# A chunked linear recurrence rearranged: the triangular inverse applied from the right to b and to the queries' b scores

**Trace summary.** The page is one execution under the profiler, slowest core; times in us unless marked ns, Lnnn a source line. Parts: engine busy times, 40 slices in busy tenths (PEclk is TensorE's granted clock), DMA queues, the critical chain, the costliest instruction groups (busy, mean ns, idle before and its releaser), DMA issues.

```text
span 2917.6 us, 56415 instructions
## 1 busy us (share of the span) xinstructions
PE 2663.8 (91%) x24182; PEld 1779.7 (61%) x24182; DVE 1366.9 (47%) x1878; ACT 983.7 (34%) x1705; POOL 189.3 (6%) x195
## 2 busy tenths in 40 slices
PE   8999999999999999999999998899999989766666
PEld 6877877878878878875433333344778865332222
DVE  5776566877866567643100001423777773000001
ACT  4435655444446555531200100202555542000000
POOL 0102000000002000000000000002333310000000
PEclk9999999999999999999999999999999999987787
DMA  8764335776763347642899999822100017999997
GB/s 304 274 258 161 127 131 210 302 267 244 297 236 135 125 166 286 229 176 107 346 421 421 421 421 421 328 81 101 42 11 17 11 47 282 421 421 421 421 419 323
DMA packets 103997, 716.99 MB, mean 246 GB/s; under 512 B 11949, under 2 KB 14381, under 8 KB 19801
## 3 DMA queue, kind: packets, MB, share of 16 engines
q1 hardware_dynamic: 93016, 663.75, 57.8%
q10 hardware_dynamic: 10752, 49.81, 4.5%
HBM read 711.65 MB, written 1.86 MB: 245 GB/s over the span
## 4 chain that ended last, share of the span: by engine, by line
PE 61%; DMA 20%; DVE 10%; ACT 6%; issue 2%; SPq 0%; ACTq 0%; DVEq 0%
DMA weight_ring<-in_stream 20%; PE banks L2130 9%; PE banks L667 7%; PE banks L669 6%; PE banks L668 6%; PE banks L1960 3%; PE banks L2495 3%; PE banks L1103 3%; PE banks L1105 2%; PE banks L1104 2%; PE banks L2539 2%; ACT front L1371 2%; PE banks L1263 1%; PE banks L2935 1%; PE banks L2021 1%
## 5 line engine op out<-in xcount | busy, mean ns | idle before, releaser
L2130 PE MATMUL banks<-weight_ring,scratch 128*32 128x256 f32 (+1 forms) x4256 | 560.3, 507 | 148.6 <-DMA weight_ring<-in_stream 147.0
L2130 PEld LDWEIGHTS banks<-weight_ring,scratch 128*32 128x32 f32 (+1 forms) x4256 | 183.1, 129 | 505.9 <-DMA weight_ring<-in_stream 258.7
L664 DVE TENSOR_TENSOR split_high<-weight_ring,split_high 128x1024 fp32r<-128x1024 f32 x198 | 242.5, 1238 | 124.0 <-ACT split_high L659 121.8
L659 ACT CAST split_high<-weight_ring 128x1024 fp32r<-128x1024 f32 x198 | 206.8, 1052 | 272.8 <-PE banks L669 199.3
L2281 DVE TENSOR_TENSOR scratch<-scratch,banks 128x512 f32<-128x512 f32 (+1 forms) x32 | 17.8, 555 | 561.5 <-PE banks L2130 561.5
L1463 DVE TENSOR_TENSOR split_high<-weight_ring,split_high 128x1024 fp32r<-128x1024 f32 x128 | 160.2, 1262 | 160.9 <-ACT split_high L1356 160.8
L667 PE MATMUL banks<-split_high,features_low 128*128 128x512 f32 x480 | 189.9, 396 | 0.2 <-DVE resid L700 0.2
L669 PE MATMUL banks<-split_high,features_high 128*128 128x512 f32 x480 | 187.1, 390 | 0.0
L668 PE MATMUL banks<-split_high,features_high 128*128 128x512 f32 x480 | 186.8, 389 | 0.0
L1356 ACT CAST split_high<-weight_ring 128x1024 fp32r<-128x1024 f32 x128 | 133.0, 1049 | 150.1 <-PE banks L1105 144.2
L2190 ACT ACTIVATE scratch<-banks 128x512 f32<-128x512 f32 (+1 forms) x32 | 15.7, 491 | 477.7 <-PE banks L2130 477.7
(11 more groups left out here) (448 smaller groups left out, 4870.2 us busy)
## 6 DMA issues: line engine op xcount, KB each, us to landing
weight_ring<-in_stream SPq DMA_DIRECT2D x628, 1024.0 KB, 9.8
scratch<-in_kept ACTq DMA_DIRECT2D x24, 1024.0 KB, 7.6
scratch<-in_pair_rows ACTq DMA_DIRECT2D x8, 448.0 KB, 3.7
scratch<-in_kept ACTq DMA_DIRECT2D x6, 512.0 KB, 5.5
scratch<-in_lora ACTq DMA_DIRECT2D x2, 1536.0 KB, 9.3
front<-in_gain_rows ACTq DMA_DIRECT2D x5, 512.0 KB, 3.7
bias<-bias_rows SPq DMA_DIRECT2D x1, 2304.0 KB
scratch<-in_routing ACTq DMA_DIRECT2D x1, 1040.5 KB, 4.9
```

Source lines behind the costliest of these rows:

```text
L659: act.copy(split[i % 4][0], source(i)).then_inc(*self.rounded.up())
L664: dve.tensor_tensor(lo, source(i), hi.bitcast(F32), ALU.subtract).then_inc(*self.rest.up())
L2130: last = pe.matmul(self.psum[q * M:(q + 1) * M, (GATE, UP, DOWN)[part], 0:W], left, w[j][:, q * W:(q + 1) * W], start=(k == 0), stop=(k == ...
```

**Timings so far.**

| | us |
|---|---|
| device time, median of 3 (2920.44 to 2925.3) | 2923.95 |
| span of the profiled execution | 2917.6 |
| PE busy in the span | 2663.8 (91%) |
| DVE busy in the span | 1366.9 (47%) |
| ACT busy in the span | 983.7 (34%) |
| loop of the recurrence, about | 2060 to 2385 |

**Computes.**

```python
def wkv_scan(r, decay, k, v, a_vec, b_vec, s0, reverse):
    def step(s, inp):
        r_t, w_t, k_t, v_t, a_t, b_t = inp
        sa = jnp.einsum('bhvk,bhk->bhv', s, a_t)
        s = s * w_t[:, :, None, :] + sa[..., None] * b_t[:, :, None, :] + v_t[..., None] * k_t[:, :, None, :]
        return s, jnp.einsum('bhvk,bhk->bhv', s, r_t)
    xs = tuple(jnp.swapaxes(t, 0, 1) for t in (r, decay, k, v, a_vec, b_vec))
    s_final, ys = lax.scan(step, s0, xs, reverse=reverse)
    return jnp.swapaxes(ys, 0, 1), s_final
...
yc_d, s_ctx = wkv_scan(r_c, dec_c, k_c, vh_c, -kk_c, kk_c * a_c, s0, reverse)
yx_d, _ = wkv_scan(r_x, dec_x, k_x, vh_x, -kk_x, kk_x * a_x, s_ctx, reverse)
```

**Modification.** The scores of a against b and k come in one product (`scores_a`), those of b against a and r in another (`scores_b`), with the inverse of the other triangle. X now multiplies b (the natural layout, all four tiles) and, for the two tiles of x, the masked b scores of the queries (`qr`). From the result come the state matrix and the queries' part of it (`mth`), and corrections that are added once to the keys and to the masked weights of the values (`kl` on TensorE, `add_keys_inside` on VectorE); `kv` and `y_inside` then need one product each in place of two, and `lak_values`, `mt` and `ht` go. The order on every engine is changed to fit.

```diff
-            def scores_ab(u):
-                for n, (lhs, rhs) in enumerate(((BT, AT), (AT, BT))):
-                    for t in range(4):
-                        for h, c in quads:
-                            last = pe.matmul(self.psum[half(c), F[h ^ c], n * 256 + t * HD:n * 256 + (t + 1) * HD],
-                                             lhs[half(h), at_], rhs[half(h), at_], start=True, stop=True)
-            def lak_values(u):
-                pe.wait_ge(lak_masked.sem, u + 1)
-                for t in range(4):
-                    for h, c in quads:
-                        last = pe.matmul(self.psum[half(c), F[2], t * P + h * HD:t * P + (h + 1) * HD],
-                                         LakT[half(c), h ^ c, t, :], self.v[half(c), t, i * P + h * HD:i * P + (h + 1) * HD],
...
+            def scores_a(u):
+                pe.wait_ge(k_saved.sem, u + 1)
+                for t in range(4):
                     for h, c in quads:
+                        out = self.psum[half(c), F[h ^ c], :].rearrange("p (n x) -> p n x", n=2)[:, :, t * HD:(t + 1) * HD]
+                        last = pe.matmul(out, AT[half(h), at_], BKT[half(h), :, at_], start=True, stop=True)
...
-            def gw(u):
+            def qr(u):
                 pe.wait_ge(x_placed.sem, 5 * u + 5)
...
-                        last = pe.matmul(self.psum[half(g ^ c), BB + g, cols(t)], X[d][half(c), g, t, :],
-                                         AW[u % 3][half(c), :, t, h * HD:(h + 1) * HD], start=True, stop=True)
+                        out = self.psum[half(g ^ c), BB + g, t * HD:(t + 1) * HD]
+                        moving = Bt[n][half(c), t * P + h * HD:t * P + (h + 1) * HD]
+                        if t < 2:
+                            out = pair(out, out.offset + 256)
+                            moving = pair(moving, Lr[d][half(c), g, 2 + t, :].offset)
+                        last = pe.matmul(out, X[d][half(c), g, t, :], moving, start=True, stop=True)
...
+            def mth(u):
+                pe.wait_ge(qr_saved.sem, u + 1)
                 for t in range(4):
                     for h, c in quads:
+                        out = self.psum[half(h), BB + c, t * HD:(t + 1) * HD]
+                        if t < 2:
+                            out = pair(out, out.offset + 256)
+                        last = pe.matmul(out, At[n][half(c), t * P + h * HD:t * P + (h + 1) * HD], qr_of(c, h ^ c, t),
+                                         start=True, stop=True)
+            def kl(u):
+                pe.wait_ge(qr_saved.sem, u + 1)
...
+                        if t < 2:
+                            out = self.psum[half(c), bank, t * P + h * HD:t * P + (h + 1) * HD]
+                            out = pair(out, out.offset + 256 + g * P + t * HD - t * P - h * HD)
+                        else:
+                            out = self.psum[half(c), Y, t * P + h * HD:t * P + (h + 1) * HD]
+                        last = pe.matmul(out, Lak[u % 2][half(c), g, t, :], qr_of(c, g, t), start=True, stop=True)
...
             def kv(u):
+                pe.wait_ge(k_added.sem, u + 1)
+                pe.wait_ge(ht_saved.sem, u + 1)
...
-                    for h, c in quads:
-                        last = pe.matmul(self.psum[half(h), BB + c, blk(t)],
-                                         Bt[n][half(c), t * P + h * HD:t * P + (h + 1) * HD], GW[half(c), h ^ c, t, HD:P],
             def y_inside(u):
-                    for h, c in quads:
-                        pe.matmul(self.psum[half(c), Y, t * P + h * HD:t * P + (h + 1) * HD], Lr[d][half(c), h ^ c, 2 + t, :],
-                                  GW[half(c), h ^ c, t, HD:P], start=False, stop=False, skip_group_check=True)
...
             def begin_x(u):
-                dve.wait_ge(lab_saved.sem, u + 1)
+                dve.wait_ge(scored_a.sem, u + 1)
...
+            def add_keys_inside(u):
+                dve.wait_ge(kl_ready.sem, u + 1)
+                dve.tensor_tensor(Kt[n][:, 0:256], self.psum[:, bank, 0:256], Kt[n][:, 0:256], ALU.add)
+                dve.tensor_tensor(Kt[n][:, 256:512], self.psum[:, Y, 256:512], Kt[n][:, 256:512], ALU.add)
+                inside = Lr[d][:, :, 0:2, :]
+                dve.tensor_tensor(inside, self.psum[:, bank, 256:512].rearrange("p (g t c) -> p g t c", g=2, t=2), inside, ALU.add)\
+                    .then_inc(*k_added.up())
...
                 if b is not None:
                     save_mt(b)
                     save_ht(b)
+                if l is not None:
+                    place(l, 2)
+                    turn_x(l, 3)
+                if b is not None:
+                    add_keys_inside(b)
```

More of the change, by code:

```diff
@@ L2741, in rwkv_scan @@
         bb, t1, nk = (self.resid[:, 2048 + i * U:2048 + (i + 1) * U] for i in range(3))
-        AT, BT, LakT = th_w, th_a, groups(Pex)
+        AT, BT = th_w, th_a
         rkr, bon = take(2 * P), self.resid[:, 3584:3840]
-        a0 = at[0]
         At = [take(U) for _ in range(3)]
-        W = take(U)
-        AW = [A[:, a0 + n * U:a0 + (6 - n) * U].rearrange("p (n x) -> p n x", n=2)[:, :, 0:U].rearrange("p n (t c) -> p n t c", t=4)
-              for n in range(3)]
+        Lak = [take(U)]
         Kt, Bt, RT, X = ([take(n) for _ in range(2)] for n in (U, U, SEQ, U))
         rt_at = at[0] - 2 * U - 2 * SEQ
+        BKT = A[:, 16832:16832 + 2 * 2048].rearrange("p (n x) -> p n x", n=2)[:, :, 0:U]
         ART = [A[:, 16320:16320 + 2 * (n - 16320)].rearrange("p (n x) -> p n x", n=2)[:, :, 0:SEQ] for n in (rt_at, rt_at + SEQ)]
@@ L2753, in rwkv_scan @@
         HT = take(SEQ)
+        kah = take(P)
         assert at[0] <= 26592
         at[0] = 26592
-        Lr = [take(U) for _ in range(2)]
-        Kt.append(A[:, self.MOD:self.MOD + U])
-        Bt.append(A[:, self.MOD + U:self.MOD + 2 * U])
+        Kt.append(take(U))
+        Bt.append(take(U))
+        Lr = [A[:, self.MOD + U:self.MOD + 2 * U], A[:, self.MOD:self.MOD + U]]
         ZX = take(2 * U)
@@ L2761, in rwkv_scan @@
         XT = ZX[:, U:2 * U].rearrange("p (g t c) -> p g t c", g=2, t=4)
-        GW = take(2 * U).rearrange("p (h t c) -> p h t c", h=2, t=4)
+        QR = take(6 * P).rearrange("p (g x) -> p g x", g=2)
         MT = take(U).rearrange("p (c t k) -> p c t k", c=2, t=4)
         Sbd = tiles(take(4 * P), 4)
-        assert at[0] == 30688
-        kah = take(P)
+        Lak.append(take(U))
         Lab = [take(U) for _ in range(2)]
@@ L2769, in rwkv_scan @@
         assert at[0] <= 33800, at[0]
-        Lr, Lab = ([groups(x) for x in y] for y in (Lr, Lab))
+        Lr, Lab, Lak = ([groups(x) for x in y] for y in (Lr, Lab, Lak))
         X = [x.rearrange("p (t g c) -> p g t c", t=4, g=2) for x in X]
@@ L2813, in blk, with pair @@
             return slice(t * HD, (t + 1) * HD)
+        def pair(x, second):
+            return bass.AP(x.tensor, x.offset, [list(x.ap[0]), [second - x.offset, 2], [1, HD]])
         def spread(m):
@@ L2850, in sums @@
                 pe.wait_ge(w_tanh.sem, u + 1)
-                if u >= 2:
-                    pe.wait_ge(lakv_saved.sem, u - 1)
-                pe.matmul(self.psum[:, F[2], :], incl_sum[d], th_w, start=True, stop=True).then_inc(*sums_incl.up())
+                pe.matmul(self.psum[:, F[0], :], incl_sum[d], th_w, start=True, stop=True).then_inc(*sums_incl.up())
                 pe.wait_ge(a_added.sem, u + 1)
@@ L2860, in turn @@
                 if b == 0:
-                    pe.wait_ge(rt_ready.sem, u + 1)
                     if u < units - 1:
                         pe.wait_ge(pc_ready.sem, u + 2)
+                        pe.wait_ge(sums_excl.sem, u + 2)
                     else:
                         pe.wait_ge(lr_masked.sem, u)
-                        pe.wait_ge(lakv_saved.sem, u)
-                elif b == 2 and u < units - 1:
-                    pe.wait_ge(sums_excl.sem, u + 2)
+                elif b == 2:
+                    pe.wait_ge(r_saved.sem, u + 1)
                 src, made, done = ((At, at_ready, turned_a), (Bt, bt_ready, turned_b), (Kt, kt_ready, turned_k))[b]
@@ new lines, in scores_b @@
+            def scores_b(u):
+                d = u % 2
+                pe.wait_ge(lak_masked.sem, u + 1)
+                for t in range(4):
+                    for h, c in quads:
+                        at_ = slice(t * P + c * HD, t * P + c * HD + HD)
+                        out = self.psum[half(c), F[h ^ c], t * HD:(t + 1) * HD]
+                        if t < 2:
+                            pe.matmul(pair(out, out.offset + 384), BT[half(h), at_], ART[d][half(h), :, at_], start=True, stop=True)
+                        else:
+                            pe.matmul(out, BT[half(h), at_], AT[half(h), at_], start=True, stop=True)
+                for t in range(2):
+                    for h, c in quads:
+                        at_ = slice(t * P + c * HD, t * P + c * HD + HD)
```

(167 more changed lines are left out.)

96 lines of the change are left out of this document (43 added, 53 removed).

**Forecast.** TensorE was taken to bound the recurrence. Of 18 us saved in its matmuls over 16 units, 5 us were given back to the new wait at kv, for 2911 us, range 2896 to 2930.

**Outcome.** Change in run time: +1.7%.

| | before | after |
|---|---|---|
| device time, median, us | 2922.3 | 2971.66 |
| ratio, 95% interval | | 1.0171 [1.0157, 1.0186] |
| span of the profiled execution, us | 2917.6 | 2970.2 |
| PE records in the span | 24182 | 22646 |
| mean pass of the recurrence, us (13 full passes) | 21.88 | 25.87 |

The account below looks back on a forecast made before the run.

Parts of the forecast that it names:

- TensorE bounds the recurrence: In the recurrence TensorE is busy 28.4 to 28.5 of 30 us at full clock, so time saved should reach the end undivided.
- The saving of matmul time, 1.1 us a unit: Changed products on TensorE go from 6.9 to 5.8 us a unit, saving 18 us over 16 units.
- VectorE's three additions to keys and masked weights at 0.42 us each: Between kl and kv, three 128x256 additions on VectorE cost 1.3 us a unit, behind a placing and three transposes.
- TensorE may stand at kv for a few tenths of a microsecond: TensorE's new wait at kv for VectorE's additions; 5 us of the 18 saved were given back for it.
- The wait of 2.3 us that the start of the inverse loses: The start of the inverse no longer waits 2.3 us for ScalarE's copy of the scores.
- The rival: VectorE, some 18 us busy per unit, sets the loop; 2 us per pass at kv, 32 us, 2938 us; slower 0.15.

**Why the prediction was wrong.**

The prediction was 18 us saved on TensorE, 5 us given back at a wait, 2911 us; measured were 2971.66 us.

- TensorE bounds the recurrence: right, and the reason why its stalls went undivided into the time. It was busy for 20.6 of the 21.9 us of a pass before.
- The saving of matmul time, 1.1 us a unit: right in its sum, too small as a whole. Read at full clock, the products that changed take 0.7 (`qr`), 0.9 (`mth`), 1.3 (`kl`), 0.5 (`kv`), 0.5 (`y_inside`), 0.9 and 1.0 (scores), together 5.8 us, as forecast. But in the changed kernel with VectorE's additions and its subtraction moved ahead of transposes, where the clock stays full, TensorE's mean busy time in a pass fell from 20.6 to 18.5 us, by 2 us. Most of the rest is the four outputs `y_state`, for which the prediction has no term: they now run in a row (0.85 us, by the rows at the end).
- VectorE's three additions to keys and masked weights at 0.42 us each: the size is right, the measured ones are 0.41 and 0.42.
- "TensorE may stand at kv for a few tenths of a microsecond", priced at 5 us in all: this is the step that failed. The stall at `kv` measured 1.26 us a pass, since the additions wait behind three transposes of 1.3 us together. The prediction named these transposes, and gave no sum for what they add to the wait: its 5 us are 0.3 us a pass.
- The second stall was missed altogether. The change moves the decay sums into the bank that the first turn overwrites, so that this turn waits for a subtraction on VectorE (`exclude`); the prediction has no term for it. It measured 1.7 to 2.1 us a pass. Put into the kernel before alone, this wait made that kernel 16 us slower.
- A third wait was missed too: `qr` now stands 0.8 us in most passes for ScalarE's last state of the unit before. No run removed it.
- The clock was missed. The rows of before showed 1.00, and the prediction took every matmul at that level; after the new stalls it is at half (0.51) for about 7 or 10 us of each pass.
- The wait of 2.3 us that the start of the inverse loses: it did go (line 3137 starts without one after). No run shows a gain from that alone.
- The rival, that TensorE stands 2 us per pass at `kv` and the time is 2938 us, had the right kind of cause. It put the stall on VectorE's amount of work, which the runs exclude (the same VectorE work in another order was 57 us faster), and knew neither the second place nor the clock.

The main cause of the slowdown is the order of VectorE's work: two of its results, the additions for `kv` and the subtraction for the first turn, come behind transposes that TensorE doesn't need as early. With these two moved ahead and nothing else changed, the kernel took 2912.53 us, 0.24% less than before the change, where it took 1.71% more. Filling the same two stalls with useless matmuls took 2945.56 us, 0.86% more than before. So of the 1.95% between the change as it is and the change well ordered, 0.85% (25 us) is the lower clock and 1.10% (32 us) is the waiting itself; by the mean passes of the traces (25.87, 23.45 and 21.15 us) the two are about equal, 2.4 and 2.3 us. The saving of the change is real, but only 7 us of it come out even in the better order: in a mean pass of 21.15 us TensorE still stands for 2.6 us, 0.8 of them at `qr`, against 1.3 before.

**What to carry to other kernels.**

When a change moves a result into another buffer, list for each buffer who must have read it before the next writer starts, and look where that reader stands in its engine's fixed order; here moving one subtraction of 0.7 us to an earlier place won 28 us. A stall of TensorE in a loop that it bounds must be priced at its length and, where the granted clock falls after it, at what the matmuls then cost at the lower level. If a recast computation has less work and is slower, fill the stalls with work that nobody reads: what this wins is the clock's share, and the rest is in the order.

**What the runs showed of the hardware.**

Stalls as short as 1.26 us were followed by a clock at half, but not always. In the changed kernel with the subtraction moved, the one such stall of a pass was followed by 3 to 7 us at the lower clock in 12 of 13 passes and by 1.00 in one. In the changed kernel with only the wait at `kv` filled, a stall of 2.08 us was followed by the lower clock in 12 of 13 passes and by 1.00 in one. In the kernel before with the new wait, a stall of 1.28 us per pass was followed by 1.00 in all 13. So the length of the stall alone did not decide. The sum of TensorE's idle time does not part them cleanly either: 2.4 to 3.8 us a pass in the first of these kernels, 1.8 to 2.9 us in the last. The work ahead of the stall differs: in the first, records of 2 columns (line 2857) end 0.6 us before it, in the last 2.2 us. Which of these decides wasn't tried and stays open.

Matmuls of one shape in a row cost less than the same ones apart. In the kernel before, a `y_state` stood alone between products of 64x64 blocks:

```profile
2203.67 0.43 PE L3013 MATMUL banks<-scratch 128*64 128x128 f32 x2
2204.03 0.67 PE L2935 MATMUL banks<-scratch 64*64 64x32 f32 x32
```

After the change four stand together:

```profile
2203.13 0.66 PE L3010 MATMUL banks<-scratch 128*64 128x128 f32 x8
2203.72 1.16 PE L2846 MATMUL banks<-scratch 64*128 64x128 f32 x16
```

From start to start one alone takes 0.36 us, so four take 1.44, and four in a row take 0.59: 0.85 us a pass. The Trainium skill, "TensorEngine Tiling (Array Packing)", Key Properties, says that a change of the tiling mode drains TensorE, which these rows fit; no run here changed the grouping alone.
